# A table load behind the attention copies, and a last product that waits block by block

### What does this kernel compute?

```python
def token_mixer(...):                      # twice, 256 tokens
    z = xn @ w_in[layer]                   # 1024 x 7168
    ...
    y_d = diff_attention(q, k, va, ...)
    gates = jax.nn.sigmoid(z[..., OFF_GATE:].reshape(b_, s_, N_BRANCH, D_MODEL))
    merged = (gates[:, :, 0] * (y_a @ w_branch_pool[layer])
              + gates[:, :, 1] * (y_b @ w_branch_conv[layer])
              + gates[:, :, 2] * (y_c @ w_branch_sgu[layer])
              + gates[:, :, 3] * (y_d @ w_branch_attn[layer]))
    return merged @ w_out[layer]

def diff_attention(...):                   # 2 blocks of 128 queries x 4 heads x 2 maps
    ...
    p = jax.nn.softmax(logits, axis=-1)
    a = (p[:, :, 0] - lam * p[:, :, 1]).astype(vb.dtype)
    outs.append(jnp.einsum('bhqk,bhkd->bhqd', a, vb))
    ...

def hybrid_layer(...):                     # twice
    ...
    y = jnp.concatenate([y_ret, y_ssd, y_sb, y_mem], axis=-1) @ w_out    # 2048 x 1024
    return x + rmsnorm(y, post_g)
```

### What was edited?

On ScalarE, the load of the exponential's table moves behind the copies of AT and PV of the step; these copies come out of PSUM with the function Copy, and for the last head of a query block a Square follows. On TensorE, the last output product no longer waits for both token blocks of YR at its start; it waits for block 0, makes that block's two products, and then does so for block 1. The order of its matrix products stays the same.

```diff
-                def out_tile(k, first=False, last=False):
+                def last_out_tile():
+                    for b in range(TB):
+                        pe.wait_ge(*drained(f"YR{b}", l))
+                        weigh(("O0", l), [(f"OY{n}{b}", [rows(b, 0, WIDE, n * WIDE)]) for n in range(2)], l,
+                              x=(yT_high[:, 0:4, :], y_lows[0]), first=False, last=True,
+                              outs=[acc[n, b] for n in range(2)], in_turn=True, done=b == TB - 1)
+
+                def out_tile(k, first=False):
...
-                          x=(yT_high[:, 4 * k:4 * k + 4, :], y_lows[k]), first=first, last=last,
-                          outs=[acc[key] for key in order], in_turn=last)
+                          x=(yT_high[:, 4 * k:4 * k + 4, :], y_lows[k]), first=first, last=False,
+                          outs=[acc[key] for key in order])
...
                 branch_turn("YR", yr, (ret_y, l + 1))
-                pe.wait_ge(*drained("YR1", l))
-                out_tile(0, last=True)
+                last_out_tile()
...
                     for n in range(2):
                         for b in range(TB):
                             gates(i, n, b)
+                        step = attention_step(2 * i + n)
+                        for kind, u in step:
+                            if kind in ("AT", "PV"):
+                                attention(kind, l, u)
                         if 2 * i + n < 6:
                             log_exp()
-                        for kind, u in attention_step(2 * i + n):
-                            attention(kind, l, u)
+                        for kind, u in step:
+                            if kind not in ("AT", "PV"):
+                                attention(kind, l, u)
                         split(("G", l, i + 1, n), (0,))
```

### What did one profiled run look like?

How to read it: one execution, slowest core, us unless ns; L and a number is a source line. 1 busy time by engine, 2 the same in 40 slices (tenths; PEclk the granted TensorE clock), 3 DMA queues, 4 the chain that set the end, 5 groups by cost and what they waited for, 6 DMA issues and landing times.

```text
span 2237.4 us, 28105 instructions
## 1 busy us (share of the span) xinstructions
PE 2191.5 (98%) x11087; PEld 1827.0 (82%) x11087; DVE 1585.2 (71%) x1333; ACT 1314.1 (59%) x1138; POOL 35.2 (2%) x56
## 2 busy tenths in 40 slices
PE   7999999999998999999999999999999999999998
PEld 5877788888777888888888888888888998898987
DVE  5565555465656888888888888888887657575664
ACT  4454544455545776676776766676676554456552
POOL 3100000000000000000000000000000000000000
PEclk9999999999998999999999999999999999999999
DMA  8554565554537999999999899999996544455442
GB/s 274 164 173 144 194 204 178 187 178 151 188 132 264 337 369 328 371 337 362 337 375 366 327 380 328 370 327 371 337 377 222 195 146 133 163 179 171 132 151 75
DMA packets 246299, 559.18 MB, mean 250 GB/s; under 512 B 11865, under 2 KB 14049, under 8 KB 245953
## 3 DMA queue, kind: packets, MB, share of 16 engines
q1 hardware_dynamic: 242368, 546.41, 68.6%
q0 software_dynamic: 3552, 10.93, 1.6%
q10 hardware_dynamic: 288, 0.59, 0.1%
HBM read 556.83 MB, written 1.06 MB: 249 GB/s over the span
## 4 chain that ended last, share of the span: by engine, by line
PE 94%; DVE 3%; ACT 2%; DMA 1%; issue 0%; SPq 0%; ACTq 0%; DVEq 0%
PE bank L859 32%; PE bank L1128 9%; PE bank L1129 9%; PE bank L1132 9%; PE bank L865 8%; PE bank L1166 5%; PE bank L1161 5%; PE bank L1159 5%; PE bank L1022 3%; PE bank L906 3%; PE bank L1097 1%; DMA ring<-w_in 1%; DVE raw_low L2063 1%; ACT top L1574 1%; PE bank L1107 0%; PE bank L1106 0%
## 5 line engine op out<-in xcount | busy, mean ns | idle before, releaser
L2436 DVE TENSOR_TENSOR w_low<-ring,w_high 128x4096 fp32r<-128x4096 f32 x168 | 739.2, 4419 | 50.7 <-ACT w_high L1786 49.1
L1786 ACT ACTIVATE w_high<-ring 128x4096 fp32r<-128x4096 f32 x168 | 610.6, 3635 | 240.7 <-DMA ring<-moe_w_down 95.5
L2063 DVE TENSOR_TENSOR raw_low<-ring,top 128x2048 fp32r<-128x2048 f32 x175 | 391.5, 2264 | 168.9 <-ACT top L1574 167.1
L1574 ACT ACTIVATE top<-ring 128x2048 fp32r<-128x2048 f32 x175 | 326.2, 1891 | 130.5 <-DMA ring<-w_in 64.6
L859 PE MATMUL bank<-top,xT_high 128*128 128x512 f32 (+1 forms) x928 | 358.3, 390 | 7.5 <-DVE xT_low L2056 6.6
L1128 PE MATMUL bank<-w_high,xg_high 128*128 128x512 f32 x896 | 358.5, 400 | 4.3 <-ACT w_high L1786 4.3
L1129 PE MATMUL bank<-w_high,xg_low 128*128 128x512 f32 x896 | 352.6, 393 | 0.0
L859 PE MATMUL bank<-top,xT_low 128*128 128x512 f32 (+1 forms) x928 | 348.5, 380 | 0.0
L1132 PE MATMUL bank<-w_low,xg_high 128*128 128x512 f32 x896 | 224.5, 392 | 0.0
L859 PE MATMUL bank<-raw_low,xT_high 128*128 128x512 f32 (+1 forms) x928 | 222.7, 378 | 0.0
L859 PEld LDWEIGHTS bank<-top,xT_high 128*128 128x128 f32 x928 | 175.2, 189 | 44.6 <-DVE xT_low L2056 7.6
(11 more groups left out here) (354 smaller groups left out, 2563.9 us busy)
## 6 DMA issues: line engine op xcount, KB each, us to landing
ring<-moe_w_gate_up SPq DMA_DIRECT2D x224, 1024.0 KB, 8.6
ring<-moe_w_down SPq DMA_DIRECT2D x112, 1024.0 KB, 9.5
ring<-w_in SPq DMA_DIRECT2D x108, 1024.0 KB, 5.1
ring<-w_out SPq DMA_DIRECT2D x24, 1024.0 KB, 4.9
ring<-ffn_w_gate_up SPq DMA_DIRECT2D x22, 1024.0 KB, 5.1
ring<-ffn_w_down SPq DMA_DIRECT2D x11, 1024.0 KB, 5.0
ring<-w_mem_kv SPq DMA_DIRECT2D x8, 1024.0 KB, 5.1
ring<-w_branch_attn SPq DMA_DIRECT2D x4, 1024.0 KB, 5.0
```

The source lines that it names most:

```text
L1574: act.activation(top_view(half), raw_view(half), ACT.Copy).then_inc(top_in, 1)
L1786: act.activation(high_slot(k), ring[:, ring_r.slot(names[k]), :], ACT.Copy).then_inc(w_high_in[r], 1)
L2063: dve.tensor_tensor(raw_view(half, raw_low), raw_view(half), top_view(half).bitcast(F32), ALU.subtract).then_inc(raw_low_in, 1)
L2436: dve.tensor_tensor(w_low[:, slot, :], ring[:, slot, :], high_slot(k).bitcast(F32), ALU.subtract).then_inc(w_low_in[r], 1)
```

### What were the times without the change?

| | before |
|---|---|
| time, median of 3 runs | 2241.24 us (2239.65 to 2242.43) |
| the profiled execution | 2239.33 us |
| its span | 2237.4 us |
| mean granted TensorE clock | 0.996 |
| TensorE busy | 2191.5 us, 98% |
| VectorE busy | 1585.2 us, 71% |
| ScalarE busy | 1314.1 us, 59% |
| HBM read | 556.83 MB |

### What was expected?

The prediction took TensorE, busy for 98% of the span, to set the time, so only its idle moments could be saved: 2241.24 - (3.9 + 1.3 = 5.2) = 2236.0 us, with a range of 2233.5 to 2239.5 us.

### Did it help?

The kernel needs nearly the same time, 0.22% less.

| | before | after |
|---|---|---|
| time, median of 15 runs | 2241.24 us (2239.64 to 2242.47) | 2236.24 us (2234.95 to 2237.36) |
| the profiled execution | 2239.33 us | 2235.38 us |
| its span | 2237.4 us | 2233.4 us |
| mean granted TensorE clock | 0.996 | 0.996 |
| TensorE busy | 2191.5 us | 2192.6 us |

The ratio of the times is 0.9978, with a 95% interval of 0.9971 to 0.9985: 5.0 us less, a small gain, clear of the noise.

A forecast was written before the change was run, and what follows sets the result against it.

The forecast's parts named there:

- first term: Branch projection (L1022) in the attention steps: TensorE's four waits for ScalarE's value copy, 3.9 us in all, should go.
- The other eight steps: Attention steps in which TensorE doesn't wait for the copy of the value product: nothing to win there.
- The last product: Last output product, each layer: waiting for the first subtraction alone starts it 0.65 us earlier, 1.3 us in two layers.
- The way to a slower end: Attention steps: copies waiting for TensorE or VectorE delay the load; six steps passing on 1.28 us give 2243.7 us; slower 0.03.
- The sum: Whole kernel: savings of 3.9 + 1.3 = 5.2 us, from 2241.24 to 2236.0 us, 0.23% less.

### Why was the prediction right?

The main cause of the 5.0 us is one dependence: the branch projection of an attention step takes a PSUM bank that ScalarE frees by copying the value product out, and a table load of 1.28 us stood between the sigmoids and that copy. TensorE waited for it four times, 3.9 us in all, and waits for it no more. With the copies alone moved ahead of the load the kernel took 2237.23 us beside 2240.76 us of before; with the value copies alone moved, 2236.99 us beside 2241.09; with the transposes' copies alone moved, which puts the value copies still later, the waits grew to 5.7 us and the time to 2246.6 us. The bank, not the earlier transposed copies, makes the gain. The rest is the last output product, which waits for one subtraction where it waited for two: 3.1 us of waiting became 1.9.

- **The size of the first term.** The forecast took all of the 3.9 us of waiting for the value copies, because in the third step the bank would be free at 140.9 us and TensorE ready only at 141.2. In the trace after, the projection starts at 141.20 us. Moving the copies alone gave 3.5 us by the medians (1.6 to 5.6 by the interval) and left no wait for the copy in the trace.
- **The other eight steps.** The forecast gave them nothing. With the load moved only in the four steps that had waited, the kernel took 2236.80 us beside 2240.76, 4.0 us less; with all twelve, and the last product as before, it was 3.5 us less. The two don't differ by more than the noise, and TensorE's idle time is 41.7 us in both.
- **The last product.** Half of the 1.30 us of two subtractions, in two layers, was to give 1.3 us. The waits fell from 3.1 to 1.9 us, 1.2 us; the first block waits for one subtraction of 0.70 us. That part alone took 2239.14 us beside 2240.76, within its interval of no change, so its share is shown by the trace and not by the timed runs.
- **The way to a slower end.** The forecast feared that copies that wait for other engines would hold the table load back, and the exponentials and weight splits with it. TensorE got no new wait from that: its idle time fell by all of the 5.1 us. In the third step the first exponential starts 0.05 us later. In the fourth the load even fills a wait: before, ScalarE stood idle for 1.59 us in front of the exponentials until VectorE had the maximum, and after, the load runs in that time and 0.29 us of idling is left.
- **The sum.** 5.2 us were forecast and 5.0 us measured, with an interval of 3.4 to 6.5 us (2241.24 times 0.0015 and 0.0029). TensorE's idle time fell by 5.1 us. The forecast left out the clock, and took every microsecond of waiting as one off the time. The profiled execution gave 1.1 us of the 5.1 back at 1.2 GHz in the stretch between the last mixer and the experts, and so shows 4.0 us; in the three profiled kernels that moved value copies and left the last product alone, TensorE's busy time grew by 1.0 to 2.0 us as well. So the waits were forecast rightly, and that the medians come within 0.2 us of the sum is in part luck: the interval doesn't tell 5.2 us from 4.0.

### What carries over to other kernels?

Put a reload of ScalarE's table behind copies that don't need it and that free a PSUM bank, and let the copy that TensorE waits for go first: other copies moved ahead of it alone made this kernel slower. It pays only where TensorE really comes to that bank too early, which the list of its waits tells line by line; here that was four steps of twelve. When the waits that go add up to the fall of TensorE's idle time, they are accounted for. Where the span falls by less, as here, look at TensorE's busy time and its clock. A product that works through token blocks in turn should wait for each block in its turn.

### What did the runs show of the hardware?

A small longer wait can go with a cost larger than itself. With the transposes' copies alone in front, four waits grew by 1.8 us in all (two from 0.98 to 1.32 us, two from 0.98 to 1.54 us), but the median grew by 5.9 us, and by 5.6 us when the same kernel was run again. In its two profiled executions TensorE's idle time was 1.9 and 1.5 us above that of before, and its busy time 4.6 and 5.7 us. The clock was at 1.2 GHz in part of the microseconds behind one of the four waits in the first execution (0.76 on average from 588 to 595 us), and behind three in the second; each time eight matmuls that take 3.67 us at full clock took 5.35 or 5.37. Behind the four waits of 0.98 us in the profile of before, all took 3.67 us. In the first execution, part of the first product of the dense layer was hit too, behind a wait for other work that was there before as well: its clock was 0.66 on average from 260 to 265 us, with 1.00 before from 257 to 262 us, and with 1.00 again in the second execution. 11 of 13 executions of this kernel had a mean clock under 0.996, and took 2 to 8 us more than the other two. That the longer waits brought the lower clock is argued from this going together; a run that lengthens one wait alone was not made. The Trainium skill's page "TensorE: Matmul & The Clock Gate", Part 1, describes such a gate, which sets the array to 1.2 or 2.4 GHz by how busy it has been; the levels of 0.50 and 1.00 in these rows agree with it.

The clock can also take back part of a saving. With the value copies ahead of the table load, TensorE reached the stretch between the last mixer and the experts some 4 us earlier, and in all four profiled kernels of that kind the mean clock from 670 to 720 us was 0.83, against 0.86 in the four others. The eight transposes behind the norm took 1.97 us after and 1.30 us before. What moved the fall to 1.2 GHz ahead of them stays open.
